# Cached values in a hybrid decoder step: probabilities stationary and pages moving, in another place, with the gate tiles spread anew

## The chip, the cores and the metric

The kernel runs on one core of a Trainium2 chip. The metric is device time in microseconds, the median of several runs. TensorE (PE) multiplies, VectorE (DVE), ScalarE (ACT) and GpSimd (POOL) do the elementwise work, and SyncE (SP) issues most of the DMAs. TensorE's granted clock stands in the profile as a share of 2.4 GHz, and it takes two values, 1.00 and 0.50 (1.2 GHz).

## What is computed

Two decoder layers run over 512 prompt tokens and 8 sample tokens, which share the weights. One projection feeds four mixers (A top-k sparse attention, B stick-breaking attention, C mLSTM, D Mamba-2) and 4096 gate logits. The samples attend to 1024 cached positions each, in 8 pages of 128 that a page table names. What the change touches is the product of the samples' attention weights with the cached values:

```python
# sample group, mixers A and B, per layer (cut to what matters)
p = jax.nn.softmax(logits, axis=-1)                          # A: over the 256 selected positions
o_a = jnp.einsum('btjgn,btnjd->btjgd', p, v_sel)             # 4 query heads, 2 value heads of 64
a = jnp.where(mask, jnp.exp(jax.nn.log_sigmoid(z) + after), 0.0)
o_b = jnp.einsum('bhtl,blhd->bthd', a, v_all)                # B: 4 heads of 64
merged = g[0] * (o_a @ w_br_a) + g[1] * (o_b @ w_br_b) + g[2] * (o_c @ w_br_c) + g[3] * (o_d @ w_br_d)
# g = sigmoid(gate logits): 32 tiles of 128 features
```

A page record holds 128 positions by 384 values (128 of A, 256 of B).

## The kernel before

Activations stand feature by token: `F` has 31 chunks of 128 features by 520 tokens. Weights come in tiles of 128 by 1024 (512 KB) through a ring `R` of four slots that SP fills in the order of the list `TILES`. Each tile is split into a leading part `WH` (ACT) and a rest `WL` (DVE, or POOL in the stages that matter here), each double-buffered, and three products (WH with XH, WH with XL, WL with XH) are summed. 

Per layer PE goes through these stages, in this order. (1) 29 projection tiles, with the key pages of the samples after the twelfth. (2) The probabilities of mixer A are transposed into `PA`, and twelve chunks are transposed to token-major (`TM`, line 695), while ACT and DVE do the convolution of D. (3) Cumulated log decays, row terms and the gates of the samples ("small stage", lines 706 to 728). (4) The states of the samples: eight broadcasts (lines 742 and 746), each waiting for a diagonal that POOL makes (lines 1749 and 1755) and followed by DVE work on the states. (5) Eight scans, four heads of C and four of D: a row is broadcast on PE (line 758), ACT makes decays of it (lines 1164 and 1166), POOL masks them and makes the state weights (lines 1708, 1768, 1770), DVE multiplies them with the products of keys and queries, and PE sums the state (787 to 794) and the output (803, 808). (6) A token loop over four blocks of 128 queries for A and B together. (7) The branch and output projections and the feed-forward part.

The 32 gate tiles are no stage of their own. PE runs them as filler: `fill(upto)` runs steps until `upto` of 512 are done, a step being three products of 128x260, and 16 steps a tile (each half of 8 steps goes to its own PSUM bank, 1 or 3). ACT empties the halves into `RB` in `drain(upto)` and, after the second half of tile q, splits tile q+2; SP stores the halves to `GATES` in DRAM and reads them back in stage 7. Where the fillers stand is a table: `PRE` ahead of the scans, `LOOP` behind each scan and `IN_T` in the token loop. ACT's `drain` and POOL's `follow` stand at places of their own in their programs, by the same table.

The cached values are read during the scans. SP loads 64 pages a layer, two per ring slot; for each page it reads the page number into a register (line 403) and issues one DMA (line 404). Scan v handles sample v, in `cached_values`: the page is the stationary operand (three loads of 128x128 a page) and 4, 2 and 2 columns of probabilities move.

```python
mm(PS[:, 7, 448 + 4 * b:448 + 4 * b + 4], slot(l, n)[:, v0:v0 + 128],
   PA[:, 32 * j + 4 * b:32 * j + 4 * b + 4], start=j == 0, stop=j == 7, skip_group_check=True)
```

Because V tiles take ring slots between the gate tiles, the splits of the scans' gate tiles don't hang on the tile before: ACT does them at the top of each scan (`IN_LOOP`), POOL behind the state weights of the scan.

Of the kernel before, what the change touches and what calls it, by code (L numbers as in the profile page):

```python
# [83 lines left out]
PRE = [0, 32, 48, 64, 72, 80, 96]  # L84
LOOP = [96 + STEPS * (v // 2 + 1) for v in range(8)]
SPENT = LOOP[-1]
IN_T = [[24, 16, 28, 12], [24, 16, 32, 14], [24, 16, 38, 14], [24, 16, 42, 12]]
TO_T = [[SPENT + sum(map(sum, IN_T[:t])) + sum(IN_T[t][:p + 1]) for p in range(4)] for t in range(NT)]
assert TO_T[-1][-1] == STEPS * NG

MIX = [("gate", q) for q in range(PRE[-1] // STEPS)]
for v in range(8):
    MIX += [("V", UPS * v + t) for t in range(UPS)]
    MIX += [("gate", q) for q in range((LOOP[v - 1] if v else PRE[-1]) // STEPS, LOOP[v] // STEPS)]
MIX += [("gate", q) for q in range(SPENT // STEPS, NG)]
TILES = ([("proj", c) for c in range(CUT)] + [("K", u) for u in range(NU)]
         + [("proj", c) for c in range(CUT, NPROJ)] + MIX + [("br", d) for d in range(KD)]
         + [("out", d) for d in range(KD)] + [("up", j) for j in range(2 * JF)] + [("down", t) for t in range(JF)])
AT = {tile: n for n, tile in enumerate(TILES)}

SPLIT_NEXT = [[q + 2] if AT["gate", q + 2] == AT["gate", q] + 2 else [] for q in range(NG - 2)] + [[], []]
IN_LOOP = [list(range((LOOP[v - 1] if v else PRE[-1]) // STEPS, LOOP[v] // STEPS)) for v in range(8)]
IN_LOOP[7] += [LOOP[7] // STEPS, LOOP[7] // STEPS + 1]
assert sorted([0, 1] + sum(SPLIT_NEXT, []) + sum(IN_LOOP, [])) == list(range(NG))

# [14 lines left out]
def trunk_kernel(nc, x_in, pages, consts, vecs, states, c_state, d_state, k_c, v_c,  # L120
# [9 lines left out]
    with ctx:  # L130
# [53 lines left out]
        PA = QB[:, :, :, :].rearrange("p c b h -> p (c b h)")  # L184
# [30 lines left out]
        tile_used = sig("tile_used", NPROJ + 2 * NU + 40 + 8 + 44 + 22)  # L215
# [103 lines left out]
        sa_own = sig("sample_a_own_value", 1)  # L319
        sa_out = sig("sample_a_output", 1)  # L320
# [36 lines left out]
        for l in range(L):  # L357
            for n in range(tiles_per):
                at[(l * tiles_per + n) % RING] += 32 if TILES[n][0] in ("K", "V") else 16
                full_at.append(at[(l * tiles_per + n) % RING])  # L360
# [38 lines left out]
        def cached(eng, l, n, u, rec, src):  # L399

            eng.wait_ge(tile_used.sem, l * tiles_per + n - RING + 1)
            for j in range(2):
                pg = eng.value_load(PT[0:1, 2 * u + j:2 * u + j + 1], min_val=0, max_val=POOL - 1)
                eng.dma_start(slot(l, n)[:, rec * j:rec * (j + 1)],
                              src[l, bass.ds(pg, 1)].rearrange("o p c -> (o p) c")).then_inc(full(l, n)[0], 16)
# [5 lines left out]
        def _(sp):  # L411
# [14 lines left out]
            for l in range(L):  # L426
# [8 lines left out]
                for u in range(NU):  # L435
                    if not by_act(u):
                        cached(sp, l, AT["K", u], u, K_REC, k_c)
# [3 lines left out]
                def keep(n):  # L441

                    if TILES[n][0] == "gate":
                        q = TILES[n][1]
                        for a in range(2):
                            sp.wait_ge(*g_out.nth(l, 2 * q + a))
                            sp.dma_start(GATES[l, q, :, HALF * a:HALF * (a + 1)],
                                         RB[:, HALF * a:HALF * (a + 1)]).then_inc(g_stored[a].sem, 16)
                for kind, i in MIX:
                    n = AT[kind, i]  # L450
                    if kind == "V":
                        cached(sp, l, n, i, V_REC, v_c)
                    else:
                        tile(l, n, w_gate[l, i], 1024)
                    keep(n - RING)
                for d in range(2):
                    tile(l, AT["br", d], w_br[l, d], 1024)
                    keep(AT["br", d] - RING)
                for n in range(AT["br", 2] - RING, AT["br", 0]):
                    keep(n)  # L460
# [27 lines left out]
        def _(pe):  # L488
# [59 lines left out]
            def cached_values(l, b):  # L548

                for u in range(UPS * b, UPS * b + UPS):  # L550
                    t = u - UPS * b
                    n = AT["V", u]
                    pe.wait_ge(*full(l, n))
                    for jj in range(2):
                        j, v0 = 2 * t + jj, V_REC * jj

                        mm(PS[:, 7, 448 + 4 * b:448 + 4 * b + 4], slot(l, n)[:, v0:v0 + 128],  # L557
                           PA[:, 32 * j + 4 * b:32 * j + 4 * b + 4], start=j == 0, stop=j == 7,
                           skip_group_check=True)
                        for c in range(2):  # L560
                            o = 480 + 16 * c + 2 * b
                            ins = mm(PS[:, 7, o:o + 2], slot(l, n)[:, v0 + 128 + 128 * c:v0 + 256 + 128 * c],  # L562
                                     PA[:, 256 + 32 * j + 4 * b + 2 * c:256 + 32 * j + 4 * b + 2 * c + 2],
                                     start=False, stop=j == 7, skip_group_check=True)
                    ins.then_inc(tile_used.sem, 1)
# [24 lines left out]
            for l in range(L):  # L590
# [97 lines left out]
                for i, (src, dst) in enumerate(TO_TM):  # L688
# [11 lines left out]
                    elif i == 9:  # L700
                        fill(PRE[2])

# [1245 lines left out]
```

## Time and profile before

| | |
|---|---|
| median of 3 runs | 2830.28 us (2822.64 to 2831.82) |
| the profiled execution | 2841.91 us, its span 2839.8 us |
| busy in the span | PE 2540.2, DVE 1285.4, ACT 1013.4, POOL 348.1 us |
| read from HBM, written to it | 233.71 MB, 27.59 MB |

The span runs from the first to the last instruction. A busy matmul record includes the time through the pipeline, so records overlap, and "idle before" is what an engine stood still ahead of an instruction. f32 products show two records each. Times in the rows count from the start of the span; all rows are of the first layer, and the second repeats them some 1406 us later.

### The profile page before, as it was taken

The numbers are of one execution on the slowest core, as the hardware profiler recorded it, in microseconds if no ns is written. First come the engines' busy times: TensorE is split into PE (matmuls) and PEld (weight loads), VectorE is DVE, ScalarE is ACT, GpSimd is POOL, SyncE is SP. The second block draws the span as 40 slices with busy tenths as digits, with TensorE's granted clock in tenths as the row PEclk, the third lists the DMA queues.
The fourth block names the chain that finished last, engine by engine and source line by source line (L and its number), as shares of the span: only waits on it lengthen the run. The fifth ranks groups of instructions, "written<-read, shape, count | busy, mean of one in ns | idle before, by whom it ended". The sixth has DMA issues, their size and how long they took to land. (4 is left out here: it accounts for less than half of the span.)

```text
span 2839.8 us, 41630 instructions
## 1 busy us (share of the span) xinstructions
PE 2540.2 (89%) x16456; PEld 2175.6 (77%) x16456; DVE 1285.4 (45%) x2047; ACT 1013.4 (36%) x1526; POOL 348.1 (12%) x390
## 2 busy tenths in 40 slices
PE   6999679989999889999888997899899997999996
PEld 5659657767887789999885686477687776999895
DVE  3329341223556465662342383422234565666623
ACT  3123431224444345552230225222244433555521
POOL 0014232112320000000000132311222100000000
PEclk9999766769999899999999997676799998999998
DMA  3362112232326122222314422122322251222221
GB/s 151 111 201 90 58 47 77 77 100 68 89 75 196 60 67 91 97 91 82 103 60 148 156 75 68 58 68 83 92 79 89 84 172 52 83 97 90 88 84 60
DMA packets 111827, 264.00 MB, mean 93 GB/s; under 512 B 13458, under 2 KB 47250, under 8 KB 110738
## 3 DMA queue, kind: packets, MB, share of 16 engines
q1 hardware_dynamic: 99074, 238.25, 26.4%
q10 hardware_dynamic: 12560, 23.11, 2.4%
q8 instruction: 130, 2.13, 0.3%
q14 instruction: 63, 0.52, 0.1%
HBM read 233.71 MB, written 27.59 MB: 92 GB/s over the span
## 5 line engine op out<-in xcount | busy, mean ns | idle before, releaser
L497 PE MATMUL PS<-XH,WH 128*128 128x260 f32 x2592 | 540.2, 290 | 47.9 <-DVE XL L1315 36.3
L1003 ACT ACTIVATE WH<-R 128x1024 fp32r<-128x1024 f32 x270 | 286.0, 1059 | 780.5 <-PE PS L497 564.9
L497 PE MATMUL PS<-XL,WH 128*128 128x260 f32 x2592 | 529.2, 286 | 4.3 <-issue 2.8
L497 PE MATMUL PS<-XH,WL 128*128 128x260 f32 x2592 | 528.1, 285 | 0.0
L1339 DVE TENSOR_TENSOR WL<-R,WH 128x1024 fp32r<-128x1024 f32 x176 | 215.7, 1226 | 555.9 <-ACT WH L1003 555.6
L497 PEld LDWEIGHTS PS<-XH,WH 128*128 128x128 f32 x2592 | 408.6, 193 | 56.7 <-issue 43.7
L497 PEld LDWEIGHTS PS<-XL,WH 128*128 128x128 f32 x2592 | 406.3, 192 | 4.7 <-issue 4.7
L497 PEld LDWEIGHTS PS<-XH,WL 128*128 128x128 f32 x2592 | 405.7, 192 | 0.0
L582 PE MATMUL PS<-XH,WH 128*128 128x260 f32 x1024 | 304.8, 298 | 16.5 <-ACT RB L1021 16.3
L1714 POOL TENSOR_TENSOR WL<-R,WH 128x1024 fp32r<-128x1024 f32 x94 | 223.3, 2376 | 730.8 <-ACT WH L1003 729.9
L582 PE MATMUL PS<-XL,WH 128*128 128x260 f32 x1024 | 298.3, 291 | 0.0
L582 PE MATMUL PS<-XH,WL 128*128 128x260 f32 x1024 | 297.0, 290 | 0.0
L582 PEld LDWEIGHTS PS<-XH,WH 128*128 128x128 f32 x1024 | 202.4, 198 | 29.9 <-issue 22.2
L582 PEld LDWEIGHTS PS<-XH,WL 128*128 128x128 f32 x1024 | 202.1, 197 | 0.0
L582 PEld LDWEIGHTS PS<-XL,WH 128*128 128x128 f32 x1024 | 202.0, 197 | 0.0
L497 PE MATMUL PS<-FR,WH 128*128 128x260 f32 x1024 | 190.8, 289 | 8.9 <-issue 8.9
L497 PEld LDWEIGHTS PS<-FR,WH 128*128 128x128 f32 x1024 | 154.4, 195 | 9.7 <-issue 9.7
L1318 DVE SCALAR_TENSOR_TENSOR S<-S,V 128x510 f32<-128x510 f32 (+1 forms) x176 | 132.1, 751 | 44.9 <-ACT S L1282 41.8
L1021 ACT ACTIVATE RB<-PS 128x260 f32<-128x260 f32 x128 | 49.6, 387 | 246.8 <-PE PS L582 144.7
L915 PE MATMUL PS<-F,R 128*128 128x260 f32 x512 | 119.4, 388 | 4.5 <-DVE F L1315 3.1
L915 PEld LDWEIGHTS PS<-F,R 128*128 128x128 f32 x512 | 94.4, 190 | 29.1 <-DVE F L1315 9.8
L562 PE MATMUL PS<-QB,R 128*128 128x2 f32 x512 | 113.0, 325 | 0.0
(311 smaller groups left out, 3398.9 us busy)
## 6 DMA issues: line engine op xcount, KB each, us to landing
R<-w_up SPq DMA_DIRECT2D x88, 512.0 KB, 3.3
R<-w_gate SPq DMA_DIRECT2D x64, 512.0 KB, 3.7
R<-w_proj SPq DMA_DIRECT2D x58, 512.0 KB, 3.3
R<-v_c SPq DMA_DIRECT2D x128, 192.0 KB, 2.4
R<-w_down SPq DMA_DIRECT2D x44, 512.0 KB, 3.2
R<-k_c SPq DMA_DIRECT2D x72, 256.0 KB, 3.3
GATES<-RB SPq DMA_DIRECT2D x128, 130.0 KB, 3.7
S<-GATES SPq DMA_DIRECT2D x64, 260.0 KB, 2.7
```

The costliest lines, as they stand in the source:

```text
L497: i = mm(PS[:, bank + a, 0:HALF], p[:, w, k * 128:(k + 1) * 128], x[:, a * HALF:(a + 1) * HALF], start=first and p is WH and x is hi, stop ...
L562: ins = mm(PS[:, 7, o:o + 2], slot(l, n)[:, v0 + 128 + 128 * c:v0 + 256 + 128 * c], PA[:, 256 + 32 * j + 4 * b + 2 * c:256 + 32 * j + 4 * ...
L582: i = mm(PS[:, 1 + 2 * a, 0:HALF], p[:, half(l, m), k * 128:(k + 1) * 128], x[:, k, a * HALF:(a + 1) * HALF], start=k == 0 and p is WH and ...
L915: ins = mm(PS[:, 4 + 2 * (q % 2) + a, 0:HALF], slot(l, nb)[:, 256 * br + 128 * k:256 * br + 128 * k + 128], F[:, o + k, a * HALF:(a + 1) * ...
L1003: do(A(WH[:, half(l, m), :], slot(l, SPLIT[m]), ACT.Copy), w_hi)
L1021: do(A(RB[:, HALF * a:HALF * (a + 1)], PS[:, 1 + 2 * a, 0:HALF], ACT.Copy), g_out)
L1318: do(v_.scalar_tensor_tensor(out, a, sc, b, o0, o1), s)
L1339: v_.tensor_tensor(WL[:, half(l, m), :], slot(l, SPLIT[m]), WH[:, half(l, m), :].bitcast(f32), ALU.subtract).then_inc(w_lo.sem, 1)
L1714: g_.tensor_tensor(WL[:, half(l, m), :], slot(l, SPLIT[m]), WH[:, half(l, m), :].bitcast(f32), ALU.subtract).then_inc(w_lo_p.sem, 1)
```

## The change

The page becomes the moving operand (384 columns), and the probabilities are stationary, 8 columns a sample and page: 4 heads of A, 4 of B (`PA` is laid out anew for it). Four samples make a "quad": four matmuls into the partitions 0, 32, 64 and 96 of one bank. There are 16 quads a layer, 2 groups of samples times 8 pages. A quad's four pages are loaded into one of two buffers, `S[:, 2:5]` and `TM[:, 7:11]`, not into the ring, and by SP alone. Quads 0 and 1 come ahead of the twelve transposes, the other 14 as pairs behind the first seven of them. At the end of a sample group ACT copies the sums to `PST`, six small products (three a group, `by_feature`) turn them to features, and DVE adds and places them (18 instructions) in the small stage rather than after the scans.

The gate steps move: 188 instead of 96 stand ahead of the scans (172 of them before the samples' states, 16 in the eight broadcasts), 136 instead of 64 in the scans (17 behind each), and 188 instead of 352 in the token loop. All 32 tiles now follow each other in the ring; tile q+2 is always split behind tile q, by ACT in `evacuate` and by POOL in `follow`. The exponential of A's probabilities moves on ACT behind the last projection tile.

```diff
-PRE = [0, 32, 48, 64, 72, 80, 96]
-LOOP = [96 + STEPS * (v // 2 + 1) for v in range(8)]
-IN_T = [[24, 16, 28, 12], [24, 16, 32, 14], [24, 16, 38, 14], [24, 16, 42, 12]]
+LAST, PAST_P = 16, 24
+IN_TM = [36, 48, 60, 72, 84, 96, 108, 112, 120, 128, 136, 144]
+CUM, ROWS, SEL, DOTS = 152, 160, 168, 172
+IN_R = [DOTS + 2 * (s + 1) for s in range(8)]
+LOOP = [IN_R[-1] + 17 * (v + 1) for v in range(8)]
+IN_T = [[12, 8, 8, 8], [12, 8, 14, 10], [12, 8, 20, 12], [12, 8, 24, 12]]
...
+QUADS_AT = [PAST_P, PAST_P] + [IN_TM[i] for i in range(7) for _ in range(2)]
+LOAD_QUADS = [[k for k in range(NQ) if (QUADS_AT[k - 2] // STEPS + RING - 1 if k >= 2 else 1) == q] for q in range(NG)]
...
+                def cached_values(k):
+                    s, j = divmod(k, PAGES)
+                    if k == 0:
+                        sp.wait_ge(*sb_a.nth(l, 0))
+                    elif k >= 2:
+                        sp.wait_ge(*quad_used.nth(l, k - 2))
+                    for g in range(4):
+                        sp.dma_start(QUAD[k % 2][:, g, :],
+                                     v_c[l, bass.ds(page(sp, PAGES * (4 * s + g) + j), 1)].rearrange("o p c -> (o p) c")
+                                     ).then_inc(quad_full[k % 2].sem, 16)
+                for q in range(NG):
+                    tile(l, AT["gate", q], w_gate[l, q], 1024)
+                    if q >= RING:
+                        keep(q - RING)
+                    for k in LOAD_QUADS[q]:
+                        cached_values(k)
...
+            def cached_values(l, k):
+                s, j = divmod(k, PAGES)
+                pe.wait_ge(quad_full[k % 2].sem, 64 * (NQ // 2 * l + k // 2 + 1))
+                for g in range(4):
+                    ins = mm(PS[32 * g:32 * g + 8, 2 * s, 0:V_REC], PA[:, PAGES * j + 4 * s + g, :], QUAD[k % 2][:, g, :],
+                             start=False, stop=j == PAGES - 1, skip_group_check=True)
+                finish(ins, quad_used)
...
+                for c in (NPROJ - 2, NPROJ - 1):
+                    pe.wait_ge(*proj_out.nth(l, c))
+                fill(LAST)
...
+                    fill(IN_TM[i])
+                    if i < 7:
+                        cached_values(l, 2 * i + 2)
+                        cached_values(l, 2 * i + 3)
+                    if i in (4, 9):
+                        by_feature(l, i // 5)
...
+                    fill(IN_R[s])
...
-                    for q in IN_LOOP[v]:
-                        split_rest(l, NPROJ + q)
                     follow(LOOP[v])
```

On SP, ahead of the scans, one gate tile, one stored tile and the first of the pages that follow. Before (every two pages fill a ring slot; the registers' loads repeat for each page):

```order
L424 DMA R<-w_gate 128x1024
L447 DMA GATES<-RB 128x260 x2
L403 TENSOR_LOAD PT
L403 ISA x2
L404 ISA
L404 DMA R<-v_c 128x384
```

Now (here the last page of one quad ends, and the first of the next begins):

```order
L465 DMA TM<-v_c 128x384
L433 DMA R<-w_gate 128x1024
L454 DMA GATES<-RB 128x260 x2
L405 TENSOR_LOAD PT
L405 ISA x2
L465 ISA
L465 DMA S<-v_c 128x384
```

Between two such gate tiles stand 8 pages now (16 at one place), where 2 stood.

On POOL, from the last splits ahead of stage 4 to the third scan (`F` of the four-fold products is the diagonal, `WL` a gate tile's rest part). Before:

```order
L1714 TENSOR_TENSOR WL<-R,WH 128x1024 x6
L1749 TENSOR_TENSOR F<-S,K 8x512 x8
L1755 TENSOR_TENSOR F<-S,K 8x1024 x4
L1708 AFFINE_SELECT F<-F 128x128 x4
L1768 COPY U<-F 128x1 x4
L1770 TENSOR_SCALAR S<-TM,U 128x64 x4
L1714 TENSOR_TENSOR WL<-R,WH 128x1024
L1708 AFFINE_SELECT F<-F 128x128 x4
L1768 COPY U<-F 128x1 x4
L1770 TENSOR_SCALAR S<-TM,U 128x64 x4
L1708 AFFINE_SELECT F<-F 128x128 x4
```

Now:

```order
L1750 TENSOR_TENSOR WL<-R,WH 128x1024 x12
L1785 TENSOR_TENSOR F<-S,K 8x512 x4
L1750 TENSOR_TENSOR WL<-R,WH 128x1024
L1785 TENSOR_TENSOR F<-S,K 8x512 x4
L1791 TENSOR_TENSOR F<-S,K 8x1024 x4
L1744 AFFINE_SELECT F<-F 128x128 x4
L1805 COPY U<-F 128x1 x4
L1807 TENSOR_SCALAR S<-TM,U 128x64 x4
L1750 TENSOR_TENSOR WL<-R,WH 128x1024
L1744 AFFINE_SELECT F<-F 128x128 x4
L1805 COPY U<-F 128x1 x4
L1807 TENSOR_SCALAR S<-TM,U 128x64 x4
```

A split now stands between the second and third diagonal, and one between any two scans (two behind the fourth scan), where it stood behind every second.

## Rows read from the trace of the kernel before

**Rows 1.** The page's first part: busy time, share of the span, instructions.
```profile
PE 2540.2 (89%) x16456; PEld 2175.6 (77%) x16456; DVE 1285.4 (45%) x2047; ACT 1013.4 (36%) x1526; POOL 348.1 (12%) x390
```

**Rows 2.** Windows by stage: PE, PEld, DVE, ACT, POOL busy (instructions), granted clock, DMA.
```profile
302.00:351.00 49.00, 29.36 (x209) 27.65 (x207) 18.71 (x42) 30.48 (x50) 9.47 (x4) 0.83 0.22 73
351.00:383.50 32.50, 26.77 (x180) 25.70 (x180) 10.26 (x35) 10.03 (x19) 5.30 (x4) 0.84 0.22 74
383.50:407.40 23.90, 19.25 (x33) 6.02 (x32) 19.29 (x19) 5.50 (x7) 13.55 (x10) 0.62 0.10 28
407.40:616.80 209.40, 191.41 (x860) 142.43 (x860) 43.98 (x66) 48.50 (x69) 43.44 (x102) 0.69 0.26 78
623.50:857.50 234.00, 222.31 (x1416) 183.10 (x1416) 109.32 (x272) 101.72 (x184) 57.95 (x56) 0.94 0.28 83
```

**Rows 3.** Windows of the eight value batches, PE alone: first, last, sum.
```profile
421.40:431.80 10.40, 10.40 (x50) 0.50 0.34 107
...
599.20:605.00 5.80, 5.80 (x51) 0.92 0.81 245
sum 71.00, PE 71.00; mean PE 8.88
```

**Rows 4.** Timeline of SP (start, length, count), then the page's DMA issues.
```profile
335.40 0.33 SPq L424 DMA_DIRECT2D R<-w_gate  x1
335.78 0.91 SPq L447 DMA_DIRECT2D GATES<-RB  x2
362.23 1.44 SPq L404 DMA_DIRECT2D R<-v_c  x2
R<-v_c SPq DMA_DIRECT2D x128, 192.0 KB, 2.4
```

**Rows 5.** Timeline of PE, stages 2 and 3 (in brackets the idle time before).
```profile
341.85 1.03 PE L695 MATMUL PS<-K,F 128*128 128x128 f32 x8
351.56 0.64 PE L706 MATMUL PS<-SMT,K 128*128 128x32 f32 x2 [8.68 <-DVE SMT L1315]
```

**Rows 6.** One window of gate steps alone, PE and PEld busy (three records a step).
```profile
828.70:844.00 15.30, 15.30 (x126) 15.16 (x126) 1.00 0.40 114
```

**Rows 7.** Timeline of PE: products into groups of 32 columns, and the samples' broadcasts.
```profile
182.64 0.40 PE L639 MATMUL PS<-R,QA 128*32 128x256 f32 x1
182.65 0.40 PE L647 MATMUL PS<-R,QB 128*32 128x256 f32 x1
...
391.58 14.02 PE L746 MATMUL PS<-F,K 8*128 8x512 f32 x16 [0.33 <-POOL F L1755]
```

**Rows 8.** Timeline of POOL: diagonals, scans, and a gate tile's rest part.
```profile
380.42 8.80 POOL L1749 TENSOR_TENSOR F<-S,K 8x512 f32<-8x512 f32 x8 [14.83 <-issue]
414.53 1.37 POOL L1708 TENSOR_SCALAR_AFFINE_SELECT F<-F 128x128 f32<-128x128 f32 x4 [13.73 <-ACT F L1166]
416.98 2.05 POOL L1770 TENSOR_SCALAR S<-TM,U 128x64 f32<-128x64 f32 x4
429.11 2.35 POOL L1714 TENSOR_TENSOR WL<-R,WH 128x1024 fp32r<-128x1024 f32 x1 [10.08 <-ACT WH L1003]
```

**Rows 9.** Timeline of ACT: the leading part of a gate tile, a half's copy.
```profile
482.39 1.06 ACT L1003 ACTIVATE WH<-R 128x1024 fp32r<-128x1024 f32 x1 [4.00 <-DMA R<-w_gate]
498.61 0.39 ACT L1021 ACTIVATE RB<-PS 128x260 f32<-128x260 f32 x1 [0.70 <-PE PS L582]
```

**Rows 10.** Timeline of PE: the broadcast of the fourth scan.
```profile
472.73 2.07 PE L758 MATMUL PS<-SROW,K 4*128 4x512 f32 x2 [3.46 <-DVE S L1315]
```

**Rows 11.** Token loop, fourth block: POOL's mask, DVE's first logits, PE's use of either.
```profile
810.57 1.37 POOL L1708 TENSOR_SCALAR_AFFINE_SELECT F<-F 128x128 f32<-128x128 f32 x4 [8.17 <-DVE F L1318]
812.49 1.02 PE L866 MATMUL PS<-F,K 128*128 128x512 f32 x2
835.50 0.69 DVE L1315 TENSOR_TENSOR S<-PS,HS 128x512 f32<-128x512 f32 x1
844.00 1.98 PE L857 MATMUL PS<-F 64*128 64x512 f32 x4
```

More of the change, by code:

```diff
@@ L436, in _ @@
                     if not by_act(u):
-                        cached(sp, l, AT["K", u], u, K_REC, k_c)
+                        cached_keys(sp, l, u)
                 for c in range(CUT, NPROJ):
                     tile(l, proj(c), w_proj[l, c], 1024)
[L441 to L455, printed above, removed]
+                def keep(q):
+                    for a in range(2):
+                        sp.wait_ge(*g_out.nth(l, 2 * q + a))
+                        sp.dma_start(GATES[l, q, :, HALF * a:HALF * (a + 1)],
+                                     RB[:, HALF * a:HALF * (a + 1)]).then_inc(g_stored[a].sem, 16)
@@ L682, in _ @@
                 finish(mm(PS[:, 7, 0:32], K[32:64, C_ONE:C_ONE + 128], DG[32:64, :], start=True, stop=True), sa_tr)
+                for s in range(2):
+                    mm(PS[:, 2 * s, 0:V_REC], K[0:1, C_SEL + 128:C_SEL + 256], K[0:1, 0:V_REC], start=True, stop=False,
+                       skip_group_check=True)
+                fill(PAST_P)
                 pe.wait_ge(*sa_trc.nth(l, 0))
                 pe.wait_ge(*sa_own.nth(l, 0))
+                cached_values(l, 0)
+                cached_values(l, 1)
                 pe.wait_ge(*rope_done.nth(l, 5))
@@ L1021, in evacuate @@
                         do(A(RB[:, HALF * a:HALF * (a + 1)], PS[:, 1 + 2 * a, 0:HALF], ACT.Copy), g_out)
-                        if a:
-                            for nxt in SPLIT_NEXT[q]:
-                                split(l, NPROJ + nxt)
+                        if a and q + 2 < NG:
+                            split(l, NPROJ + q + 2)
                         yield 2 * q + a + 1
@@ L1109, in _ @@
                     token_major(c)
-                token_major(7)
-                drain(PRE[1])
-                for i in range(8, len(TO_TM)):
+                for i in range(7, len(TO_TM)):
                     token_major(i)
-                drain(PRE[2])
                 act.wait_ge(*sm_v.nth(l, 0))
@@ L1149, in _ @@
                 do(A(S[0:8, 3, 0:512], PS[0:8, 2, :], ACT.Copy), r_trc)
-                drain(PRE[6])
+                drain(DOTS)
+                for s in range(8):
+                    drain(IN_R[s])
                 for c in range(2):
```

150 lines of the change are left out of this document (74 added, 76 removed).

## The prediction, made before the run

> **What bounds the kernel now.** I read the busy time first [rows 1]: PE works 89% of the span, no other engine half of it. Then the windows by stage [rows 2], since an average says nothing of one stage. Of the five stages the change touches, PE is busy 191.4 of 209.4 us in the scans and 222.3 of 234 in the token loop; in stage 2 it stands still 19.6 of 49 us, and in the samples' states (383.5 to 407.4) DVE is as busy as PE (19.3 us each). So PE is the bound where filler covers the other engines. The gate steps are that cover: the question is not only what leaves PE, but who is late where the cover goes. The scans run at a mean granted clock of 0.69, the token loop at 0.94.
>
> All sums are per layer, times two at the end.
>
> **What is removed.** The eight value batches take 10.4 us each at half clock and 5.8 at nearly full, 71.0 together [rows 3], nothing beside them on PE. This goes from the scans.
>
> **What is added on PE.** 16 quads of four products of 384 columns. A 512-column f32 product has a record of 1.02 us at full clock [rows 11] and 2.07 at half [rows 10]; less the pipeline, 0.85 and 1.7, so one of 384 takes 0.64 or 1.28. Do four run at once? In the key stage products into different groups of 32 columns start 0.01 us apart [rows 7]; four groups no row shows. All four at once: 0.7 us a quad; in pairs: 1.3; one behind the other: 2.6, or 5.1 at half clock. I take 0.7, since the rows' pair is of the same kind: 128 rows, 32 columns, f32.
> The Trainium skill, TensorEngine Tiling (Array Packing), section Tiling Modes, lists 128x32 as four independent tiles, which would give the 0.7; another page, TensorE: Matmul & The Clock Gate, section Measured speedup vs the span model, has 2.38 times for three column groups, from which I estimate 2.56 / 3 = 0.9 us. By either the sum below stays, since something else binds.
>
> **Stage 2: the loads become the bound.** One page costs SP 1.10 us: two issues span 1.44, less one issue of 0.34 [rows 4]. It lands 2.4 us later. A ring tile and its two stores cost 0.4 + 0.9 = 1.3 [rows 4]. A pair of quads is 8 pages, so SP needs 8 x 1.10 + 1.3 = 10.1 us a pair. PE needs for it one transpose (0.5, of the eight records in 1.03 that are two of them) [rows 5], 12 steps (15.3 / 42 = 0.365 each, 4.4) [rows 6] and two quads (1.4): 6.3. PE will stand some 3.5 us a pair. The start: PE ends the projections 0.7 us into the window of stage 2 [rows 2], waits some 2 for ACT's copies of the last tile (the gate banks are the projections' own), then 24 steps, the probabilities and two clearing products: quads 0 and 1 at 316. From there 56 pages, 61.6, and five groups of 1.3: 384; landing and quad: 387.5. Five transposes, 36 steps and the small products, 16.8: 404. Behind that the wait for the log decays stays (8.68 us before [rows 5]; now 7.6, ACT's logarithms begin behind its drain): 412 instead of 351.6. **+60** (57 to 64), of which 35 are the 96 steps moved in. Were the quads serial at full clock, PE's 10.1 a pair would be the same.
>
> **Stage 3**, until the first diagonal: 28 steps stay of 48. DVE has the 18 small instructions now ahead of the products that PE waits for, 18 x 0.19 = 3.5 us; then the chain DVE, ACT, DVE, ACT, POOL runs as before with PE idle behind it. From the chain's lengths I get 28 us for 32: **-4** (-6 to 0).
>
> **Stage 4**, 23.9 us: POOL's diagonals take 2.2 us a broadcast [rows 8]. Between the second and third now stands a split that waits until PE is through step 176, then ACT's leading part, 1.06 [rows 9], then 2.35 on POOL [rows 8]: the third diagonal is ready some 8 us later than before. The 16 steps cost 6 us at full and 12 at half clock. The granted mean here is 0.62 [rows 2]; the eight products of 8 rows ran back to back for 14.0 us [rows 7], 1.75 each, which is half clock. At half clock: 8 + 6 = **+15**; at full clock DVE's 19.3 us [rows 2] and POOL's some 20 (diagonals and split) cover nearly all: +3. I take **+11**.
>
> **Stage 5**, 209.4 us. Removed 71.0, added 72 steps = 26.3; on PE alone this were -44.7, and the two waits of 3.46 us for DVE (the second behind the third scan) [rows 10] would vanish in filler. But POOL's program now runs: state weights of scan v, rest part of the tile that ends in fill v, state weights of scan v+1. From the step at which PE ends a tile: ACT's half and leading part 0.39 + 1.06 [rows 9], POOL's rest part 2.35, masks, copies and weights 4.5 (414.53 to 419.03) [rows 8], DVE's first product 0.7: 9.3 us until PE may go on. PE has only the rest of its 17 steps and 2.4 us of first products to fill it with. A tile ends 4, 3, 2, 1 and 17, 16, 15, 14 steps into fills 0 to 6. So PE stands 2 us behind scan 0, and 6 to 7 behind scans 3 to 6; behind 1 and 3 ACT also waits for DVE's mLSTM output (6.9 us) before it drains. Sum of idle in the seven gaps with these delays: 34 us; before it was 7, the two waits named. -44.7 + 27 = -18; the fill behind the last scan covers 5 us of the wait for the norm, and the clock gives back a little of what the value batches held at half and takes some for the new gaps. **-17** (-36 if it stays at full, -10 if half).
>
> **Stage 6**, 234 us: 164 steps = 59.9 us leave. What was covered comes up. Block 4: POOL's mask for the cumulated sum ends at 811.94, PE came at 812.49 [rows 11]: of 12 steps less (4.4 us) only 0.5 is won. The same in the other blocks (0.4 to 2.0). The 8 steps less before the values: 1.1 of 2.9. Behind the values 20 steps go in the first block, 18 in the others: blocks 1 to 3 win 6.6 to 9.7 with the slack left over; in block 4 DVE's top-k ends at 835.5, its first maximum at 837.1, and PE came at 844.0 [rows 11], so the block wins 6.9 and no more. Sum 10.5 + 10.7 + 10.4 + 6.9 = 38.5. Each block gets a new gap of some 4 us in front of the cumulated sums; if the clock then falls for some of the 8 us behind it, 2.5 each in three blocks are lost: **-31** (-38 to -20). The end of the scans gives -1.
>
> **Sum**: 60 - 4 + 11 - 17 - 31 - 1 = +18 a layer, +36 in all: span 2876, the execution 2878 for 2841.9. That one lies 11.6 above the median 2830.3, so I predict **2867 us**. Its own range, with the ends of three or four terms together, is 2835 to 2905.
>
> **Rivals.**
> *The gain comes through.* With the value batches gone the scans and the states run at full clock, and the gaps are too short to lose it: 60 - 4 + 3 - 36 - 38 - 1 = -16 a layer, 2798 us, **faster**. For it: the last value batch ran at 0.92 [rows 3], and the token loop, close to gapless, at 0.94 [rows 2]. Against it: the states, with gaps and narrow products, ran at 0.62 [rows 2], and gaps of 6 us are to come in four scans. It decides if the mean clock of the scans rises above 0.9. Chance 0.22.
> *Loads that keep up.* If SP issued a page in half the time, or the wait lay elsewhere, a pair would take 6.3 us: -25 a layer, 2817. Every page of the rows cost 1.10. The Trainium skill, Trainium Kernel Development and Optimization, section Key Constraints, says that issuing from several engines only saves the sequencer's issue time; that time is just what would bind here, and the change issues from one. Chance 0.05.
> *Quads one behind the other and at half clock.* 10.2 us of quads a pair plus 5 to 9 of the rest: 17 instead of 10.1, +48 a layer, 2960, **slower**. Against it are the column groups of the key stage, which overlap at full clock. Chance 0.07.
> *Nothing much.* Half of the clock's gain: 2822 to 2839. Chance 0.10.
>
> **How the numbers follow.** About 0.3% (8.5 us) can be told from no change. The forecast has 0.56, and of its range nearly all is slower. Slower: 0.56 + 0.07 = 0.63; same: 0.10; faster: 0.22 + 0.05 = 0.27. The range leaves out the serial case and the end of the first rival: 2795 to 2910.
>
> **What would show it.** In the profile after: SP issuing pages without a pause from the first quad to the last, pairs 10 us apart, PE waiting for DMA about 3.5 us a pair; quad products starting within 0.01 us of each other; PE's waits in the scans ended by DVE products, whose own wait is ended by POOL; POOL's rest part waiting for ACT's WH; in the token loop waits for POOL's mask of 3 to 4 us. Wrong would be: pairs in 7 us, no POOL wait between scans, or a scan stage under 180 us.

## The result and the profile after

Both kernels, timed on the same chip: before 2830.7 us (median of 4), after **2905.6 us** (median of 4, 2905.0 to 2915.2). The ratio is 1.028, with a 95% interval of 1.025 to 1.031: slower by 75 us. The forecast was 2867, slower by 36. The sign held, and 2905.6 lies at the upper end of the range (2795 to 2910); the size was half of what came.

The profiled execution of after has a span of 2902.3 us; that of before had 2839.8. PE works less and the span is longer, as the first line of its profile shows against [rows 1] (81 us of PE work gone, 62 us of span added):

```profile
PE 2458.8 (85%) x15976; PEld 2060.8 (71%) x15976; DVE 1288.8 (44%) x2065; ACT 1015.8 (35%) x1530; POOL 349.1 (12%) x390
```

The windows by stage, first layer, in the order of [rows 2] (window, its length, then PE, PEld, DVE, ACT, POOL busy with instructions, granted clock, DMA share, GB/s):

```profile
305.90:420.40 114.50, 84.23 (x636) 69.42 (x634) 24.28 (x48) 43.74 (x72) 23.68 (x10) 0.88 0.57 171
420.40:447.20 26.80, 17.34 (x120) 16.61 (x120) 11.12 (x50) 9.26 (x17) 4.42 (x3) 0.82 0.22 70
447.20:488.80 41.60, 35.24 (x80) 16.75 (x80) 19.03 (x19) 6.95 (x9) 16.08 (x11) 0.50 0.06 19
488.80:681.70 192.90, 146.26 (x693) 101.11 (x692) 44.29 (x66) 55.22 (x81) 50.46 (x105) 0.78 0.12 36
686.60:891.80 205.20, 167.53 (x925) 125.59 (x925) 106.73 (x263) 83.52 (x154) 34.25 (x46) 0.92 0.19 57
```

Read the second column against [rows 2]: the stage with the quads (first line) has more than doubled, and PE stands 30 us in it. The scans (fourth line) lost 45 us of PE work and only 16 us of time. The samples' states (third line) are at a granted clock of 0.50 from end to end.

In the table a stage begins with PE's first instruction of it. So stage 2 of before runs from 302.7 to 351.6, which is 0.1 us less and stage 3 0.6 us less than in the windows of [rows 2].

| stage, us a layer | forecast | first layer | second layer |
|---|---|---|---|
| 2, probabilities, quads, transposes | +60 | +65.6 | +68.8 |
| 3, small products | -4 | -5.2 | -5.4 |
| 4, samples' states | +11 | +17.7 | +17.0 |
| 5, scans | -17 | -16.5 | -15.6 |
| end of the scans | -1 | -1.8 | -1.8 |
| 6, token loop | -31 | -28.8 | -29.3 |
| sum | +18 | +31.0 | +33.7 |

The stages give +64.7 over both layers for +36. What lies outside them differs by -2.2 in all (+3.3 and -7.0 in key stages and projections, +1.5 at the end), in code that the change doesn't touch.

**Stage 2.** PE's timeline at the first two pairs of quads (start, length, count, idle before and what ended it), without the gate steps between:

```profile
320.44 0.83 PE L570 MATMUL PS<-S,QB 128*8 128x384 f32 x8
321.08 0.83 PE L570 MATMUL PS<-TM,QB 128*8 128x384 f32 x8
321.84 0.66 PE L723 MATMUL PS<-K,F 128*128 128x128 f32 x4
...
328.04 0.83 PE L570 MATMUL PS<-S,QB 128*8 128x384 f32 x8 [1.23 <-DMA S<-v_c]
333.42 1.47 PE L570 MATMUL PS<-TM,QB 128*8 128x384 f32 x8 [4.54 <-DMA TM<-v_c]
```

The second quad starts 0.64 us behind the first: the four products (x8 in the records, two a product) run side by side, as forecast. From there on PE waits for pages. SP's own timeline shows why:

```profile
327.86 2.51 SPq L465 DMA_DIRECT2D TM<-v_c  x3
330.42 0.43 SPq L433 DMA_DIRECT2D R<-w_gate  x1
330.89 0.91 SPq L454 DMA_DIRECT2D GATES<-RB  x2
332.56 3.64 SPq L465 DMA_DIRECT2D S<-v_c  x4
```

Page issues are 1.10 us apart (median of 56). From 321.3 to 392.4 SP's pauses of over 0.3 us are 1.4 us together. PE's waits in this stage, longest first (engine, line, waited for, sum in us, times, longest):

```profile
PE PS L570 <- DMA TM<-v_c: 18.8, 7, 4.5
PE PS L570 <- DMA S<-v_c: 2.2, 2, 1.2
```

**Stages 4, 5 and 6**, PE's waits in the windows 447.2 to 488.8, 488.8 to 681.7 and 686.6 to 891.8 (there the first two):

```profile
PE PS L773 <- POOL F L1785: 14.6, 2, 8.2
```
```profile
PE PS L811 <- DVE F L1350: 26.6, 4, 6.9
PE PS L808 <- DVE F L1350: 13.2, 4, 5.1
PE PS L601 <- ACT RB L1049: 5.3, 2, 3.2
```
```profile
PE PS L896 <- POOL F L1744: 15.9, 4, 4.8
PE PS L907 <- POOL F L1744: 6.9, 4, 1.7
```

What stands behind a wait for DVE in the scans is seen at the fourth gap, all engines:

```profile
595.74 2.35 POOL L1750 TENSOR_TENSOR WL<-R,WH 128x1024 fp32r<-128x1024 f32 x1 [2.82 <-ACT WH L1031]
596.68 2.21 ACT L1201 ACTIVATE F<-PS,RT 128x512 f32<-128x512 f32 x4 [1.08 <-PE PS L790]
598.16 1.39 POOL L1744 TENSOR_SCALAR_AFFINE_SELECT F<-F 128x128 f32<-128x128 f32 x4
598.92 1.27 ACT L1203 ACTIVATE F<-F 128x1280 f32<-128x1280 f32 x1
599.61 0.93 POOL L1805 COPY U<-F 128x1 f32<-128x1 f32 x4
600.63 2.06 POOL L1807 TENSOR_SCALAR S<-TM,U 128x64 f32<-128x64 f32 x4
602.78 1.27 DVE L1350 TENSOR_TENSOR F<-F,PS 128x512 f32<-128x512 f32 x2 [14.91 <-POOL S L1807]
603.52 1.65 PE L811 MATMUL PS<-F 128*128 128x256 f32 x4 [6.93 <-DVE F L1350]
```

POOL waits for ACT's leading part of a gate tile, makes the rest part, then masks, copies and weights for the scan; DVE starts behind the last of them, and PE behind DVE. That is the chain of the forecast, link by link.

The other gaps in the scans are PE's waits at L808 behind scans 0 to 2. The first of them, 5.1 us, stood in before too, where its line is L776:

```profile
PE PS L776 <- DVE F L1315: 5.1, 1, 5.1
```

### The profile page after: what moved, and what is told of

It reads as the page before. It is cut to its first block and busy times, and to the rows that moved or that the text cites. A ratio compares the mean times of both kernels' runs of the same rounds, so it can differ in the third digit from the quotient of the medians.

```text
span 2902.3 us, 40698 instructions
## 1 busy us (share of the span) xinstructions
PE 2458.8 (85%) x15976; PEld 2060.8 (71%) x15976; DVE 1288.8 (44%) x2065; ACT 1015.8 (35%) x1530; POOL 349.1 (12%) x390
## 5 line engine op out<-in xcount | busy, mean ns | idle before, releaser
L514 PE MATMUL PS<-XH,WH 128*128 128x260 f32 x2592 | 538.0, 289 | 47.9 <-DVE XL L1350 36.3
L514 PEld LDWEIGHTS PS<-XH,WH 128*128 128x128 f32 x2592 | 406.8, 192 | 56.6 <-issue 43.8
L514 PEld LDWEIGHTS PS<-XL,WH 128*128 128x128 f32 x2592 | 404.7, 191 | 4.8 <-issue 4.8
L514 PEld LDWEIGHTS PS<-XH,WL 128*128 128x128 f32 x2592 | 404.3, 191 | 0.0
L601 PE MATMUL PS<-XH,WH 128*128 128x260 f32 x1024 | 320.7, 313 | 24.0 <-ACT RB L1049 20.1
L601 PEld LDWEIGHTS PS<-XH,WH 128*128 128x128 f32 x1024 | 212.9, 208 | 65.6 <-issue 47.9
L601 PEld LDWEIGHTS PS<-XL,WH 128*128 128x128 f32 x1024 | 213.1, 208 | 0.0
L601 PEld LDWEIGHTS PS<-XH,WL 128*128 128x128 f32 x1024 | 212.5, 208 | 0.0
L1350 DVE TENSOR_TENSOR F<-F,PS 128x512 f32<-128x512 f32 (+1 forms) x64 | 31.2, 487 | 208.7 <-POOL S L1807 194.9
```

The lines of the kernel that those rows point to most:

```text
L514: i = mm(PS[:, bank + a, 0:HALF], p[:, w, k * 128:(k + 1) * 128], x[:, a * HALF:(a + 1) * HALF], start=first and p is WH and x is hi, stop ...
L601: i = mm(PS[:, 1 + 2 * a, 0:HALF], p[:, half(l, m), k * 128:(k + 1) * 128], x[:, k, a * HALF:(a + 1) * HALF], start=k == 0 and p is WH and ...
L1350: do(v_.tensor_tensor(out, a, b, op), s)
```

## The experiments

Stages are from the profiled execution. The first layer stands first where two numbers are given. Each run is one execution, but for the two marked "median of 4". The runs were made on several chips: before took 2834.5 us beside four of them (before once more, fixed pages, no steps in the states, sixteen steps a scan); 2825.8 beside GpSimd's loads, the old table and the first and third hybrid; 2824.3 beside another table and the second and fourth hybrid; and 2830.7 beside after. So a difference from after can be some 6 us off, and the stages say more than the whole.

### The kernel before, once more

> The kernel before, profiled once more, to see where one execution differs from another. The first profiled execution (2841.9) lay 11.6 us above the median 2830.3 and I took those 11.6 off the forecast. If they are one execution's luck, this one comes out near 2830 with the same five stages (49, 32, 24, 209, 234 us), and the 10 us lie in the projections and the key stage, which the change doesn't touch. If a profiled execution of this kernel is always longer, it gives 2840 again.

It took 2832.3 us with a span of 2830.0. The five stages came as in the first layer, but not in the second, where the scans and the token loop were shorter than in the profile that I had (first two rows: this execution; last two: the one of before that the forecast used):

```profile
1813.10:2018.40 205.30, 187.20 (x861) 142.75 (x861) 43.97 (x66) 48.56 (x69) 43.66 (x102) 0.70 0.27 80
2024.80:2253.40 228.60, 217.08 (x1417) 179.07 (x1417) 108.09 (x272) 101.94 (x184) 58.07 (x56) 0.97 0.29 86
```
```profile
1814.40:2023.20 208.80, 190.80 (x860) 142.47 (x860) 43.90 (x66) 48.52 (x69) 43.42 (x102) 0.69 0.27 79
2029.90:2264.40 234.50, 222.52 (x1417) 183.11 (x1417) 109.26 (x272) 101.83 (x184) 57.96 (x56) 0.94 0.28 84
```

So the 10 us are luck of one execution, as the first half of the expectation said, but 9.4 of them lie in the very stages that the change touches, in the token loop at a granted clock of 0.94 for 0.97, and not in the projections. Against this execution the second layer's stages grow by 43 us (546.5 to 589.5), not by 34.

### Pages from fixed places

```diff
-   v_c[l, bass.ds(page(sp, PAGES * (4 * s + g) + j), 1)]...
+   v_c[l, PAGES * (4 * s + g) + j]
```

> After, but the 64 value pages a layer come from fixed places: the look-up in the page table (register load, arithmetic, check) is left out for them, so the values are not those of the reference's pages. All bytes and products are the same. Theory (SP's issue of 1.10 us a page binds stage 2): an issue costs 0.35 to 0.4, a pair of quads needs SP some 8 x 0.38 + 1.3 = 4.4 us, and PE, with 4.4 of steps, 1.1 of transposes and 1.4 of quads, sets the pair at 6.5 to 7 instead of 10.6. Stage 2 falls from 114.5 to some 87, by 27 a layer, the whole to about 2850. Rival (the landing of 2.4 to 3.3 us, or the transfers themselves, bind): pairs stay above 9.5 us, the whole above 2895.

The kernel leaves out the look-up, so its values are those of other pages. It took 2869.7 us, 36 less than after, where 55 were expected. Stage 2 took 97.9 and 91.1 us, the six pairs 8.5 and 7.7 us each. SP now issued a page in 0.48 (median) and stood idle 20 and 16 us of the stream. The windows over the six pairs of either layer, and SP's landings (KB each, median us to landing), which were 2.7 and 2.6 in after:

```profile
324.70:375.50 50.80, 42.46 (x344) 33.88 (x345) 19.44 (x34) 22.33 (x38) 11.87 (x5) 0.93 0.84 268
1743.90:1790.40 46.50, 39.74 (x344) 30.65 (x344) 19.46 (x34) 22.55 (x39) 11.85 (x5) 1.00 0.90 296
```
```profile
S<-v_c SPq DMA_DIRECT2D x28, 192.0 KB, 3.8
TM<-v_c SPq DMA_DIRECT2D x28, 192.0 KB, 3.8
```

SP's issue did bind: without the look-up a pair is 2 to 3 us shorter. But the next bounds lie close behind it. PE is busy 7.1 and 6.6 us a pair, where the forecast had 6.3, and still waits 1.4 and 1.1 us a pair for pages. The 16 DMA engines are busy 84 to 90% (71 to 73% in after), and a page takes 3.8 us to land for 2.6; SP in turn waits 13.5 and 11.6 us for PE to free a buffer. That the load on the DMA engines makes the landing longer fits these rows, but no run separates it from the two buffers. Stage 2 fell by 43 us over both layers; 7 of them came back elsewhere, 3 in the second token loop.

### GpSimd issues half of the pages

```diff
+   odd_values(1)
+   follow(PAST_P)
+   for i in range(7):
+       odd_values(2 * i + 3)     # four look-ups and page DMAs on GpSimd
+       follow(IN_TM[i])          # its rest parts
    follow(DOTS)
```

> After, but GpSimd issues the pages of the odd quads (the buffer in TM) and SyncE those of the even ones. With fixed pages the pairs took 8.5 and 7.7 us, not the 6.5 to 7 that I gave for them, at a DMA share of 0.84 to 0.90: behind the issue lies the transfer. Theory: if GpSimd issues a page in up to 1.3 us, a pair costs it 4 x 1.3 + 1.8 (its rest parts, 2.35 for each 16 steps) = 7 us and SyncE 5.7, so the transfers bind at 8: six pairs win 2.5 each and the start 2, stage 2 takes 97, the whole 2872. Rival (GpSimd's issue costs more, 2 us a page): a pair takes it 9.8 us, stage 2 stays above 110, the whole above 2895; and its page issues stand ahead of rest parts that PE waits for, which could make it slower than after.

2921.0 us: 15 slower than after, and the stages grew by as much: stage 2 took 125.4 and 122.6, for 114.5 and 117.7. Neither price was right: GpSimd issues a page in 1.15 us when nothing holds it, but single issues came late. Here are the third and fourth page of a quad and, from the issues of the window 326.6 to 326.62, the third one's time to landing (5.9 us):

```profile
326.59 0.54 POOL L1780 DMA_DIRECT2D TM<-v_c  x1 [0.61 <-issue]
332.88 0.55 POOL L1780 DMA_DIRECT2D TM<-v_c  x1 [5.75 <-issue]
...
TM<-v_c POOLq DMA_DIRECT2D x1, 192.0 KB, 5.9
```

The view names nothing that ends the 5.75 us, but the landings do: the page before landed at 332.49, and the late issue starts 0.39 us behind that. Counted over the whole run, GpSimd issues 64 pages, and seven of them are held like this within a quad, the 8th, 15th, 22nd, 36th, 43rd, 50th and 64th. Each starts 0.39 or 0.40 us behind the landing of the page before it, 2.4 to 5.7 us after its look-up was done. At the 29th and 57th, which the same step of seven names, the page before had landed already. So every seventh page behind the first was issued only when all before it had landed; why seven, no run shows. The pauses of up to 6.0 us in front of a quad's first page are something else: there GpSimd waits until PE has used the buffer, as SP does.

The direction is clear: stage 2 became longer, not shorter. The Trainium skill, Trainium Kernel Development and Optimization, section Key Constraints, says that several issuing engines save only issue time. Here SP was rid of half of the issues, and the kernel took longer for it.

### No steps in the samples' states

```diff
- CUM, ROWS, SEL, DOTS = 152, 160, 168, 172
- IN_R = [DOTS + 2 * (s + 1) for s in range(8)]
+ CUM, ROWS, SEL, DOTS = 152, 160, 168, 188
+ IN_R = [DOTS for s in range(8)]
```

> After, but the 16 gate steps between the broadcasts of the samples' states stand ahead of the first broadcast, where PE waits 8 us for POOL. Theory (the split inside stage 4 and the steps at half clock make its +17.7): stage 4 falls from 41.6 to 24, as before, and stage 3 grows by 0 to 1, since 6 us of steps lie in the 8 us wait: -17 a layer, the whole at 2871. Rival 1 (the stage is long since its gaps and narrow products hold the clock at half whatever stands between): only the wait of 6.3 us goes and the rest of the steps, 12 us, too, but stage 3 takes 6: -12 a layer, 2881. Rival 2 (POOL's rest part now stands ahead of the first diagonal and delays the stage by its 2.35 us and ACT's 1.06): -14.

2884.9 us, 21 less than after. Stages 3 and 4, first layer:

```profile
421.00:451.80 30.80, 24.84 (x168) 23.94 (x168) 11.12 (x50) 13.46 (x23) 6.84 (x4) 0.85 0.25 86
451.80:477.40 25.60, 21.36 (x33) 5.83 (x33) 21.14 (x19) 2.74 (x4) 14.11 (x10) 0.55 0.00 0
```

Stage 4 fell by 16.0, stage 3 grew by 4.0: the 16 steps waited 3.2 us for ACT's copies and so overran the 8 us of cover. -12 a layer in these two stages is the first rival's sum, by another route (the theory had 2871, this rival 2881). What it settles is the price: split, wait and steps at half clock cost stage 4 16 us, against the 25.6 that this stage takes at half clock without them (before once more: 24.7 and 25.5). It doesn't tell the split's wait from the steps, since both went.

### Sixteen steps a scan

```diff
- LOOP = [IN_R[-1] + 17 * (v + 1) for v in range(8)]
- IN_T = [[12, 8, 8, 8], [12, 8, 14, 10], [12, 8, 20, 12], [12, 8, 24, 12]]
+ LOOP = [IN_R[-1] + 16 * (v + 1) for v in range(8)]
+ IN_T = [[14, 8, 8, 8], [14, 8, 14, 10], [14, 8, 20, 12], [14, 8, 24, 12]]
```

> After, but 16 gate steps behind each scan instead of 17, so every fill ends a tile 4 steps in; the 8 steps freed stand two each in front of the cumulated sums of the token loop, where PE waits 4 us. Theory (where in the fill a tile ends sets when POOL is through with its rest part, and so the gaps of 6.2 to 6.9 us behind scans 3 to 6): these four gaps fall to 2 to 3 us like those behind scans 0 to 2: scans 193 - 3 - 16 = 174, the token loop unchanged within 1 us, the whole at 2868. Rival (ACT's and DVE's own work of a scan sets the gaps, not the tile): the gaps stay and grow by the step taken out, the scans stay at 191 to 193, the whole at 2903 to 2906.

2882.6 us, 23 less, where 2868 was expected. The scans took 178.7 and 178.6 us for 192.9 and 193.3 (174 was expected), the token loop 1 us less. PE's waits in the scans, against 26.6 and 13.2 in after:

```profile
PE PS L811 <- DVE F L1350: 13.7, 4, 4.2
PE PS L808 <- DVE F L1350: 16.1, 4, 5.1
```

The four gaps behind scans 3 to 6, which were 6.2 to 6.9 us, fell to 2.6 to 4.2, though ACT and DVE do the same work in a scan. So the step within a fill at which a tile ends sets them, as the forecast had it. The gaps behind the first scans grew by 2.9 us. The 8 steps moved to the token loop cost nothing there.

### The value product with the old table

```diff
+ LAST, PAST_P = 0, 0
+ IN_TM = [0, 0, 0, 0, 0, 0, 0, 32, 32, 48, 48, 48]
+ CUM, ROWS, SEL, DOTS = 64, 72, 80, 96
+ IN_R = [DOTS] * 8
+ LOOP = [96 + STEPS * (v // 2 + 1) for v in range(8)]
+ IN_T = [[24, 16, 28, 12], [24, 16, 32, 14], [24, 16, 38, 14], [24, 16, 42, 12]]
```

> After's value product and its place, but the gate steps go by the table of before: 48 ahead of the cumulated sums, none in front of the quads or in the samples' states, 16 behind every second scan (64 in the scans for 136), 352 in the token loop for 188. It undoes the table alone. By my terms: stage 2, 16 quads at SP's 5.05 each = 81 with PE idle beside it, plus start, five transposes, 48 steps and the wait of 7.5: 120 (before 49, after 114.5); stages 3 and 4 as before, 32 and 24; scans: PE's 191.4 - 71 = 120 plus 6 us of gap in each of eight: 165; token loop 234. Sum 582, which is after's 586: the whole at 2895. Rival (the table is what costs, as it put steps at half clock and before late chains): 565 or less a layer, under 2865. Rival (the table is what saves): over 600 a layer, above 2930.

2883.0 us, 22 less than after and 57 more than before on the same chip (2825.8). The layers' stages sum to 572.9 and 579.5, where 582 was expected. Stages 2, 5 and 6 (3 took 37.4, 4 took 25.6):

```profile
304.50:410.20 105.70, 56.97 (x348) 31.89 (x347) 20.25 (x48) 32.75 (x54) 9.47 (x4) 0.64 0.48 140
...
473.10:634.70 161.60, 115.35 (x476) 70.28 (x476) 43.99 (x66) 46.49 (x67) 38.96 (x100) 0.76 0.07 20
641.40:877.30 235.90, 219.57 (x1416) 181.06 (x1417) 106.64 (x263) 102.00 (x184) 58.04 (x56) 0.96 0.28 83
```

The outcome lies between the theory (2895) and the first rival (under 2865). The table is not what saves after; it costs 18 us against before on the same chip, and 23 by the stages. But most of the loss is there without it: stage 2 is 57 us longer than in before with no added step in it, and stage 3 is 5.5 longer.

### Another table for after

```diff
+ CUM, ROWS, SEL, DOTS = 152, 160, 168, 172
+ IN_R = [DOTS] * 8
+ LOOP = [DOTS + 16 * (v + 1) for v in range(8)]
+ IN_T = [[18, 8, 8, 8], [18, 8, 14, 10], [18, 8, 20, 12], [18, 8, 24, 12]]
```

> After, with another table: no gate steps between the broadcasts of the samples' states, 16 instead of 17 behind each scan with a tile ending 4 steps in, and the 24 steps freed stand six each in front of the cumulated sums of the token loop, where PE waits 3.2 to 4.9 us for GpSimd's mask. The value product and its loads are after's. From the runs before: stage 4 -16, stage 3 unchanged (no step is added there), scans -14.5, token loop +0 to +2 for 24 steps of 0.365 = 8.8 us in 16 us of gaps: -29 a layer, the whole at 2847. If the steps in the token loop aren't hidden (+9), 2862. Theory: no table takes after below before (2830), since stage 2 alone costs 57 us more than all that the table and the product give back.

2838.2 us, 67 less than after, and 14 above before on the same chip (2824.3, median of 7, 2820.4 to 2835.0). Stage 4 25.6, scans 177.2, and the token loop, with 24 steps more, 200.9 where after has 205.2:

```profile
473.70:650.90 177.20, 142.20 (x668) 95.14 (x668) 46.66 (x66) 53.77 (x79) 49.94 (x104) 0.81 0.12 36
656.60:857.40 200.80, 172.64 (x996) 133.94 (x997) 107.32 (x263) 86.69 (x159) 38.75 (x48) 0.93 0.22 66
```

The steps there were hidden, and more than that. Each against before on its own chip, after loses 75 us and this table 14. So about four fifths of after's loss are the table's, in the sense that a better one wins them back. The 14 us of a single execution can't be told from before with certainty: its two profiled executions have 1101 and 1111 us in the stages of both layers, this run has 1106. That no table takes after below before is thus not shown.

### The new form at the old place

The pages come through the ring in the scans again, one sample a scan, and only the product's form is the new one. Its bank is 6, free behind each scan; half of the batch stands ahead of the gate steps, half behind them, so that ring slots come free in time.

```diff
-   mm(PS[:, 7, 448 + 4 * b:...], slot(l, n)[:, v0:v0 + 128], PA[:, 32 * j + 4 * b:...], ...)
-   for c in range(2):
-       ins = mm(PS[:, 7, o:o + 2], slot(l, n)[:, v0 + 128 + 128 * c:...], PA[...], ...)
+   g = j % 4
+   ins = mm(PS[32 * g:32 * g + 8, 6, 0:V_REC], PA[:, PAGES * j + b, :],
+            slot(l, n)[:, v0:v0 + V_REC], start=j < 4, stop=j >= 4, skip_group_check=True)
...
+   mm(PS[:, 7, 448 + 4 * b:448 + 4 * b + 4], PST[:, 0:128], PICK[:, 0:4], start=True, stop=True)
...
-                   cached_values(l, v)          # ahead of the states' products
...
+                   cached_values(l, v, (0, 1))
                    fill(LOOP[v])
+                   cached_values(l, v, (2, 3))
```

> Before, with only the form of the product changed: the pages still come through the ring during the scans, one sample a scan; probabilities stationary, pages moving, four pages side by side in the four column groups of bank 6 (free behind each scan), ScalarE copies the bank out, and three small products with a sum of four identity blocks add the groups and turn the result to one feature a partition. Gate table of before. By the quads' 0.7 us a scan's values cost PE 1.4 + 0.4 for 8.9: -57 a layer on PE. Theory: some of it comes back as waits of PE for DVE (the value batch stood in the middle of the scan and covered them): scans 209 -> 170, nothing else moves, the whole at 2755. Rival (the scans are bound by the chain ACT, POOL, DVE of 24 us a scan that after shows with 6 us of steps in it): scans at 195 or more, the whole at 2805.

2735.5 us: 90 less than before on the same chip (2825.8). The scans fell from 209 to 155.1 and 156.4 us, more than forecast, at a mean clock of 0.82 for 0.69:

```profile
409.90:565.00 155.10, 134.83 (x653) 77.79 (x653) 43.97 (x66) 52.54 (x77) 42.22 (x102) 0.82 0.34 105
```

No other stage moved by more than 2 us. The rival, scans bound by a chain of 24 us each, falls: a scan takes 19.4 here. POOL makes its rest parts behind every second scan here and behind each in after, which fits, but no run changed that alone.

```diff
+                       values_out(v)            # v = 1, 3: ahead of the wait for c_h
                        act.wait_ge(*c_h.nth(l, c))
...
+               for q in IN_LOOP[7]:              # the next tiles' splits, behind the last copy
+                   if q >= SPENT // STEPS:
+                       split(l, NPROJ + q)
```

> As h1_hybrid (new form of the product at the old place), with two waits taken away: behind scans 1 and 3 ScalarE copies the values out before it waits for VectorE's division (PE stood 4.04 us each time), and the split of the two tiles that follow the scans, which waits for their loads, stands behind the last copy (4.54 us). Theory: 12 us a layer less, the whole at 2712. Rival (the time moves to the waits behind, as ScalarE's part of the mLSTM output then comes later): half of that, 2724.

**2718.5 us** (median of 4), 0.962 of before, interval 0.958 to 0.965: faster than both kernels. The scans took 144.8 and 148.9 us. The three waits of 4.0 to 4.5 are gone, and a new one of 4.0 (5.1 in the second layer) came at the end of the scans, where PE waits for ACT; hence 17 us where 24 were expected. Around a batch, PE's timeline:

```profile
429.38 2.32 PE L820 MATMUL PS<-F,K 128*64 128x512 f32 x8
431.62 0.83 PE L564 MATMUL PS<-R,QB 128*8 128x384 f32 x8
438.35 0.83 PE L564 MATMUL PS<-R,QB 128*8 128x384 f32 x8
439.11 1.12 PE L790 MATMUL PS<-F 64*128 64x512 f32 x2
440.16 0.38 PE L571 MATMUL PS<-PICK,PST 128*128 128x4 f32 x2
440.41 0.59 PE L575 MATMUL PS<-PICK,PST 128*128 128x2 f32 x4
```

Two rounds of 0.83 us and 0.8 of small products stand where 5.8 to 10.4 us stood [rows 3].

> As h1_hybrid, and 16 gate steps behind every scan instead of every second: 64 steps more in the scans, 16 less in each block of the token loop, all of them behind the values (28, 32, 38, 42 become 12, 16, 22, 26). Theory: in the scans the 23 us of steps fill gaps of 12 and add 11; the token loop gives 20 of 23 back, as it gave 6.9 to 9.7 a block in after: the whole some 15 to 20 us under h1_hybrid. Rival (no gaps left to fill in the scans): equal to h1_hybrid within 5 us.

2728.7 us, 7 less than the first hybrid, where 15 to 20 were expected; with one execution each, 7 us are hardly clear of noise. Scans 179.9 and 174.8, token loop 206.0 and 210.1. The token loop gave back 28 and 24 us for 23 us of steps, but the scans took 25 and 18 us more, and the fills of scans 4 to 7 waited 1.3 to 4.1 us each.

> As h2_hybrid16 (16 gate steps behind every scan), with the split of the tiles behind the scans moved behind the last copy of values (PE stood 4.83 us there). Theory: 4 us a layer less, the whole at 2720, since the waits of 3.2 to 3.8 us in the fills of scans 4 to 7 stay. Against h3_hybrid it tells whether steps in the scans or in the token loop are worth more, once the value batches are short.

2726.2 us (median of 4), 0.964 of before, interval 0.961 to 0.968, where 2720 was expected. It is 8 slower than the hybrid with 8 steps a scan. The 64 steps more, 23 us of work, lengthen the scans by 31.5 and 29.0 us and shorten the token loop by 28.9 and 24.4. PE's idle time in the first layer's scans grew from 14.9 to 23.9 us: with short batches the steps don't fill the gaps there.

## Why the prediction was right and wrong

**The step that failed** is the size of the terms. The mechanisms came as forecast, but the change was put at +36 us and came as +75. Three terms make the difference: stage 2, put at +60 a layer, measured +65.6 and +68.8; stage 4, put at +11, measured +17.7 and +17.0; and 11.6 us were taken off the sum for an execution of before that lay above its median. The other stages together are 2 us off.

**What bounds** was read rightly. Of the terms, stages 3 and 5, the end of the scans and stage 6 came within 2.2 us of the forecast in both layers, and their mechanisms are in the rows: POOL's rest part in the scans' chain, gaps of 6.2 to 6.9 behind scans 3 to 6, waits for POOL's mask in the token loop. The waits for DVE in the scans sum to 40 us where I had 34; 5.1 of the 40 stood in before too (L776), and both my 34 and my 7 for before leave them out. PE's idle time in the scans grew by 28.6 us (18.0 to 46.6) where I had 27, and its work fell by 45.2 where I had 44.7. So the term came out by its own working, and nothing is left that the clock's rise from 0.69 to 0.78 would have paid.

**The quad** at 0.7 us: 0.64. The Trainium skill, TensorEngine Tiling (Array Packing), section Tiling Modes, counts four independent tiles there; the trace agrees.

**Stage 2** was mis-sized by 5.6 and 8.8 us. The mechanism held (SP never rests, 1.10 a page, PE waits for DMA), two sizes did not. The first page was issued 15.4 us after the projections, not 13.4. And the stream of 56 pages took 71.0 and 73.6 us, not 68.1: I had multiplied the median issue and added no pause. It had 1.4 and 3.2 us of pauses, in the second layer one of 2.2 for a ring slot; the rest are issues above the median. After's 114.5 in the first layer is at the low end: in three runs that leave this stage as it is (no steps in the states, sixteen steps, another table) it took 115.4 to 118.8 us.

**Stage 4** failed by a choice. I had +15 at half clock and +3 at full, saw a mean of 0.62, and took +11 between them. The stage came at 0.50 throughout, +17.7 and +17.0, so the +15 was short too. The mean of 0.62 was no price of its own: the stage without steps takes 25.6 us at half clock (another table for after: 0.50), and the 23.9 I had read came with its first 4.5 us at 1.00 and its last 15.9 at 0.50. The stage had to be priced at the level at which its products of 8 rows ran in the rows.

**The 11.6 us** that I took off because the profiled execution lay above its median were taken off once too often. Some 9 of them lay in scans and token loop of the second layer, which after replaces by its own. After's profiled execution lies on its median (2905.8 and 2905.6), so nothing was to be taken off it; that could not be known beforehand, and it is luck of which execution was profiled. 29 us of the miss of 39 are the stages' sum, 12 this, and -2 the rest.

**The rivals.** That the gain comes through: the scans' clock rose to 0.78, not above 0.9. That loads keep up: no, pairs took 10.6 and 10.8 us; and with SP's issue cut to less than half they take 7.7 to 8.5, not the 6.3 of this rival. The issue time that the rule of the Trainium skill (Key Constraints) speaks of was what bound here, but a second queue made the kernel slower. Quads one behind the other at half clock: no, a quad takes 0.64 us.

**The cause, in three parts.** First layer's stages: before 554.7 to 555.0; new form at the old place 503.0 (-52); new form at the new place, old table 572.9 (+70); with its table, after, 585.9 (+13). The change's good idea is worth 52 us a layer. Its place spends more than all of it: 64 pages by look-up through one queue in a stage that lasts 49 us. Of the +70, stage 2 is 55, stage 3 and the scans are 6.5 each. The last two aren't the loads': with the place, the order of the ring, the splits of the gate tiles, an exponential on ACT and DVE's 18 instructions moved too, and no run takes these apart. With the best table tried the new place stands at 551.5, still 48 above the old place.

Three things are left open: the first hybrid also moved the batch from the middle of the scan to its end, so form and that move aren't told apart; what binds the pairs once SP's look-up is gone; and why GpSimd's every seventh issue waits.

## What to carry to other kernels

A form of a product and the place where it runs are two changes. Price the loads of the new place by the queue that issues them, page by page with its look-up, and keep them where they are if the new form works there too. Filler steps that feed a chain of other engines (copy, split, rest part) are not free cover: where in the filler a tile ends can matter more than how many steps there are.

## What the runs showed of the hardware

- Four products with 8 stationary and 384 moving columns, each in its own group of 32 columns, take 0.64 us together in after's first quads, 0.16 each, though a single record is 0.49. Eight pages are 1.3 us of that; with the pages stationary and 4 or 2 columns moving they took 5.8 to 10.4 [rows 3].
- With 192 KB a DMA, landing (median) went from 2.6 to 3.8 us when the DMA share rose from 0.73 to 0.84, at 268 GB/s; at 0.90 the core moved 296 GB/s. The Trainium skill, DMA: Bandwidth & Descriptors, section Where 436 GB/s comes from, puts the limit of HBM for a core at some 358 GB/s. The means of these stretches stay below it; single slices of 1.3 us in them show up to 394 GB/s, all traffic counted, so the figure is no cap on a short burst here.
- A page looked up in a table costs SP 1.10 us an issue, one at a fixed place 0.48.
- GpSimd issued pages at 1.15 us, but every seventh behind the first only once all before it had landed: seven of 64 were held, for 2.4 to 5.7 us, and each started 0.39 to 0.40 us behind the landing.
- A stage of waits and 8-row products (4) took 25.5 or 25.6 us at a mean clock of 0.50 to 0.59 in every variant without steps in it, and 23.9 to 25.5 in before. In after, at 0.50, the records of two filler steps in it span 1.67 us, 0.83 each where [rows 6] give 0.365 at 1.00.
